# A two-layer hybrid trunk on one core: merges of both directions in one instruction, gates, router and down projection with operands swapped, ring slots released by their readers

## The edit

- **Merges.** U and DD change from (chunk, direction) to (direction, chunk) order. One COPY_PREDICATED writes both directions of a set (`both_ways`, `blocks`) where two did. From the second level on, `merge_d` reads PSUM (`BACK`) instead of `RS`, though it still waits for ACT's copy to `RS` (`back_sb`). At the first level the merges of U now come before those of DD; at levels 2 to 6 DD's sets 0 and 1 come before U's, and DD's set 2 after. ACT's wait for `d_merged` before the copy to `RS` is gone.
- **Gates.** `w16` is padded with zeros to 32 columns and becomes the stationary operand, `hT` moves, in three groups of up to 512 tokens. Input feature block k goes to output partitions 32(k%4) to 32(k%4)+31. ACT copies the groups to SBUF (`gate_rows`), and one matmul a tile with `quarter_sum` adds the four quarters and transposes them back.
- **Router.** The same with `wr` and one tile of tokens; the pipeline has one stage more (T+3 steps).
- **Down projection.** `hid` is stationary and the weights move: latents in 2 x 8 matmuls of 512 columns, then context in 8 x 4 matmuls of 256 columns, each output quarter j at partitions 32j to 32j+31 of one bank. The output needs no transposes back; `yeT`, `back` and ACT's 16 scalings are gone. G2 is spread over the partitions once a layer (`diag2`, into `g1b`) and DVE multiplies it in when it evicts, latents while PE works on context, then context. Context rows are gathered and scattered as 128 rows of 256 numbers (`xres_q`, `xnorm_q`) where there were 32 of 1024, and DVE writes the list of these rows after the top-k. The transposes of gathered context are 2 instead of 8.
- **Ring.** ACT releases the gate and up slots when it has seen the half's last product (`gu_ps`), DVE releases both down slots after the context output. PE's own waits are gone. Slot 4 was released halfway through the down projection, now at its end.

The diff, cut to its core:

```diff
-        def both_ways(pair_of, c, s):
-
-            view = pair_of[:, c, 0, :]
-            return bass.AP(view.tensor, view.offset, [view.ap[0], (2 * s, P // (2 * s)), (P + s, 2), (1, s)])
+        def both_ways(pair_of, a, b, s):
+
+            view = pair_of[:, 0, a:b, :]
+            return bass.AP(view.tensor, view.offset, [view.ap[0], (2 * s, (b - a) * P // (2 * s)), (N + s, 2), (1, s)])
+
+        def blocks(ap, s):
+            return ap.rearrange("p c n -> p (c n)").rearrange("p (a h n) -> p a h n", h=2, n=s)
...
-                        for k in range(KT):
-                            mm(ps[:, 7 * BANK + 16 * u:7 * BANK + 16 * u + 16], hT[:, k, P * u:P * u + P], w16[:, k, :],
-                               start=(k == 0), stop=(k == KT - 1))
+                        if t in GATE_TILES:
...
+                            for k in range(KT):
+                                j = k % 4
+                                last = mm(GATE_ROWS[g][32 * j:32 * j + 32, 0:b - a], w16[:, k, :], hT[:, k, a:b],
+                                          start=(k < 4), stop=(k >= 4))
+                            last.then_inc(gate_rows_ps, 1)
+                pe.wait_ge(gate_rows_sb, 3)
+                for u in range(T):
+                    mm(ps[:, 7 * BANK + 16 * u:7 * BANK + 16 * u + 16], gate_rows[:, P * u:P * u + P], quarter_sum,
+                       start=True, stop=True)
...
                         for k in range(KT):
-                            last = mm(ps[:, 6 * BANK:6 * BANK + EXPERTS], h2T[u % 2][:, k, :], wr[:, k, :],
-                                      start=(k == 0), stop=(k == KT - 1))
-                        last.then_inc(logits_ps, 1)
+                            j = k % 4
+                            last = mm(ps[32 * j:32 * j + 32, 6 * BANK:6 * BANK + P], wr[:, k, :], h2T[u % 2][:, k, :],
+                                      start=(k < 4), stop=(k >= 4))
+                        last.then_inc(logit_rows_ps, 1)
...
-                            if m % 4 == 3:
-                                pe.wait_ge(E["gu_ps"], m + 1)
-                                pe.sem_inc(ring_free[2 * half], 1)
-                                pe.sem_inc(ring_free[2 * half + 1], 1)
...
-                        for m in range(KT):
-                            half = m // 4
-                            if m % 4 == 0:
-                                arrived(4 + half)
-                            if m >= 2:
-                                pe.wait_ge(E["ye_ch"], 2 * (m - 1))
-                            at = (6 + m % 2) * BANK
+                        for half in range(2):
+                            arrived(4 + half)
+                            at = (6 + half) * BANK
                             for k in range(KT):
-                                last = mm(ps[:, at:at + CAP], slot(4 + half)[:, k, P * (m % 4):P * (m % 4) + P],
-                                          hid[:, k, :], start=(k == 0), stop=(k == KT - 1))
-                            last.then_inc(E["dn_ps"], 1)
-                            if m % 4 == 3:
-                                pe.wait_ge(E["dn_ps"], m + 1)
-                                pe.sem_inc(ring_free[4 + half], 1)
-                            if m >= 1:
-                                back(m - 1)
+                                last = mm(ps[:, at:at + BANK], hid[:, k, 0:CAPL], slot(4 + half)[:, k, :],
+                                          start=(k == 0), stop=(k == KT - 1))
+                        last.then_inc(E["ye_ps"], 1)
+                        for k in range(KT):
+                            for j in range(QUARTERS):
+                                at = QW * (j % 2)
+                                last = mm(ps[CAPC * j:CAPC * j + CAPC, 3 * BANK:3 * BANK + QW], hid[:, k, CAPL:CAP],
+                                          slot(4 + j // 2)[:, k, at:at + QW], start=(k == 0), stop=(k == KT - 1))
+                        last.then_inc(E["ye_ps"], 1)
...
                             act.wait_ge(back_ps, 3 * i + g + 1)
-                            if i:
-                                act.wait_ge(d_merged, 3 * i + g + 1)
                             f(RS[:, a:b], chunks(BACK[g])[:, 0:b - a], ACT.Copy).then_inc(back_sb, 1)
...
+                            if m % 4 == 3:
+                                act.sem_inc(ring_free[m // 4 * 2], 1)
+                                act.sem_inc(ring_free[m // 4 * 2 + 1], 1)
...
                     def merge_u(i, s, g, a, b):
                         dve.wait_ge(u_ps, 3 * i + g + 1)
-                        for h in range(2):
-                            last = v.copy_predicated(part(U[:, a:b, h], s, h), part(over(partner[i], b - a), s, h),
-                                                     part(chunks(PROD[g])[:, 0:b - a], s, h))
-                        last.then_inc(u_merged, 1)
+                        v.copy_predicated(both_ways(U, a, b, s), over(partner[i], b - a),
+                                          blocks(chunks(PROD[g])[:, 0:b - a], s)).then_inc(u_merged, 1)
...
-                        v.tensor_scalar(yeL[b], ps[:, 0:D], cur[:, b, 0:1], None, ALU.mult).then_inc(E["ye_sb"], 1)
+                        v.scalar_tensor_tensor(out=yeL[b], in0=ps[:, 6 * BANK:8 * BANK], scalar=cur[:, b, 0:1],
+                                               in1=g1b[:, 0, :], op0=ALU.mult, op1=ALU.mult).then_inc(E["ye_sb"], 1)
+                        dve.wait_ge(E["ye_ps"], 2)
+                        for half in range(2):
+                            dve.sem_inc(ring_free[4 + half], 1)
+                        v.scalar_tensor_tensor(out=yeC[b], in0=ps[:, 3 * BANK:3 * BANK + QW], scalar=cur[:, b, 1:2],
+                                               in1=g1b[:, 1, 0:QW], op0=ALU.mult, op1=ALU.mult).then_inc(E["ye_sb"], 1)
```

More of the change, by code:

```diff
@@ L825, in _ @@
                 yT3 = yT.rearrange("p (k n) -> p k n", k=KT)
-                for i in range(T + 2):
+                for i in range(T + 3):
                     if i < T:
@@ L1308, in _ @@
                         if i < 6:
-                            for g in (1, 2):
+                            for g in (range(2, 3) if i else range(3)):
                                 merge_d(i, s, g, *SETS[g])
```

187 lines of the change are left out of this document (108 added, 79 removed).

## What the kernel has to compute

```python
def trunk_layer(x, cond, s0, ...):
    sh1, sc1, g1, sh2, sc2, g2 = split(silu(cond) @ w_ada + b_ada)
    h = rms_norm(x, norm1_w) * (1 + sc1) + sh1
    x = x + g1 * parallel_mixers(h, s0, ...)[0]
    h = rms_norm(x, norm2_w) * (1 + sc2) + sh2
    return x + g2 * expert_choice_ffn(h, w_router, w_gate, w_up, w_down)

# in parallel_mixers: h @ w_in, whose columns hold q, k, v, z, 16 gate columns (beta and decay
# of 4 heads, 2 directions), a gated convolution and a Fourier branch.
# DeltaNet in chunks, both directions, per head:
    lmat = where(strict, (k * beta) @ k.T * decay, 0)
    sol = triangular_solve(lmat + eye, rhs, unit_diagonal=True)

def expert_choice_ffn(h, w_router, w_gate, w_up, w_down):
    aff = softmax(t @ w_router)                       # 16 experts
    top_w, top_i = top_k(aff.T, cap)                  # latents: 128 tokens each, context: 32
    hid = silu(xe @ w_gate) * (xe @ w_up)
    ye = (hid @ w_down) * top_w[..., None]
    out = zeros_like(t).at[top_i].add(ye)
```

## Where the time went without the edit

| | |
|---|---|
| median of 3 runs | 4424.92 us (4420.19 to 4425.79) |
| profiled execution | 4423.44 us, of it 4421.5 us span (first to last instruction) |
| PE matmul busy | 3990.9 us, 90% of the span |
| PE weight loads busy | 3222.2 us, 73% |
| DVE, ACT, POOL busy | 1300.1, 1032.3, 1316.2 us (29, 23, 30%) |
| mean granted TensorE clock | 0.952 of full speed |
| DMA | 614.91 MB, mean 139 GB/s |

### Its profile

The page is one execution under the profiler, slowest core; times in us unless marked ns, Lnnn a source line. Parts: engine busy times, 40 slices in busy tenths (PEclk is TensorE's granted clock), DMA queues, the critical chain, the costliest instruction groups (busy, mean ns, idle before and its releaser), DMA issues. The chain is left out here.

```text
span 4421.5 us, 56797 instructions
## 1 busy us (share of the span) xinstructions
PE 3990.9 (90%) x22911; PEld 3222.2 (73%) x22911; DVE 1300.1 (29%) x2754; ACT 1032.3 (23%) x2405; POOL 1316.2 (30%) x1080
## 2 busy tenths in 40 slices
PE   7998988989959999999978988988995899999996
PEld 4576675645549999999966675665543899999995
DVE  3366375401241011111026375472025011111012
ACT  2333333201301111111133333331122111111112
POOL 0548357200112222222208357460010222122221
PEclk7999999999979999999969999999997999999998
DMA  6011011014337777777431011111142577777774
GB/s 243 25 46 47 22 39 34 25 49 165 109 135 238 238 260 241 243 255 251 146 85 46 24 39 34 40 44 38 62 152 105 186 258 237 247 257 244 249 239 163
DMA packets 402728, 614.91 MB, mean 139 GB/s; under 512 B 15110, under 2 KB 167916, under 8 KB 402636
## 3 DMA queue, kind: packets, MB, share of 16 engines
q1 hardware_dynamic: 389980, 570.63, 37.8%
q0 software_dynamic: 12672, 43.26, 4.2%
HBM read 561.42 MB, written 53.48 MB: 139 GB/s over the span
## 5 line engine op out<-in xcount | busy, mean ns | idle before, releaser
L905 PE MATMUL ps<-area,ring 128*128 128x160 f32 x8192 | 1133.3, 300 | 27.4 <-DMA ring<-in_w_up_dram 27.4
L905 PEld LDWEIGHTS ps<-area,ring 128*128 128x128 f32 x8192 | 1118.9, 191 | 40.2 <-issue 39.1
L573 PE MATMUL ps<-ring 128*128 128x512 f32 (+1 forms) x1920 | 709.6, 530 | 31.9 <-DMA ring<-in_w_in_dram 22.5
L573 PEld LDWEIGHTS ps<-ring 128*128 128x128 f32 x1920 | 367.9, 193 | 365.6 <-issue 350.9
L938 PE MATMUL ps<-area,ring 128*128 128x160 f32 x4096 | 597.2, 300 | 0.0
L938 PEld LDWEIGHTS ps<-area,ring 128*128 128x128 f32 x4096 | 562.8, 190 | 4.2
L536 PE MATMUL ps<-cst,area 128*128 128x128 f32 (+3 forms) x2188 | 330.4, 286 | 193.1 <-DVE area L1444 77.1
L1609 POOL DMA_INDIRECT xres<-area,curi x64 | 95.6, 1493 | 1174.3 <-DVE area L1486 1164.6
L536 PEld LDWEIGHTS ps<-cst,area 128*128 128x128 f32 (+3 forms) x2188 | 255.8, 148 | 242.6 <-issue 81.8
L1480 DVE TENSOR_TENSOR area<-ps,area 128x160 f32<-128x160 f32 x256 | 83.1, 325 | 1051.1 <-ACT area L1136 1051.1
L1136 ACT ACTIVATE area<-ps 128x160 f32<-128x160 f32 x256 | 77.8, 304 | 1027.6 <-PE ps L905 1027.6
(11 more groups left out here) (237 smaller groups left out, 4435.9 us busy)
## 6 DMA issues: line engine op xcount, KB each, us to landing
ring<-in_w_gate_dram SPq DMA_DIRECT2D x64, 2048.0 KB, 7.8
ring<-in_w_up_dram SPq DMA_DIRECT2D x64, 2048.0 KB, 12.7
ring<-in_w_down_dram SPq DMA_DIRECT2D x64, 2048.0 KB, 8.7
ring<-in_w_ada_dram SPq DMA_DIRECT2D x64, 512.0 KB, 3.8
area<-xres SPq DMA_DIRECT2D x50, 512.0 KB, 4.2
ring<-in_w_in_dram SPq DMA_DIRECT2D x48, 512.0 KB, 6.1
area<-in_w_ada_dram SPq DMA_DIRECT2D x32, 512.0 KB, 13.7
xres<-area SPq DMA_DIRECT2D x28, 512.0 KB, 2.6
```

The costliest lines, as they stand in the source:

```text
L573: last = mm(dst[:, a:b], hw[:, j, k, :], hT[:, k, a:b], start=(k == 0), stop=(k == KT - 1))
L905: last = mm(ps[:, at:at + CAP], slot(2 * half + i)[:, k, P * (m % 4):P * (m % 4) + P], xeT[b][:, k, :], start=(k == 0), stop=(k == KT - 1))
```

## On the chip

Run time went down by 5.0%.

The changed kernel takes 4202.26 us (median of 4 runs, 4195.75 to 4204.26) where the kernel before took 4422.56 beside it (4 runs, 4420.1 to 4425.79). The ratio is 0.9499, its 95% interval 0.9482 to 0.9515: faster by 220 us. The forecast was 4320 us, its terms a sum of -110. The profiled execution has a span of 4199.7 us at a mean clock of 0.954.

A forecast was written before the change was run, and what follows sets the result against it. Experts were taken as bound by PE's instruction stream, inverses by PE and DVE in turn. Experts -32, inverses -60, router -12, gates -6 sum to -110 us from 4423.4: 4313, plus 5 and 1.5 gives 4320 us; range 4195 to 4395.

The forecast's parts named there:

- The context part: Expert's down projection: 64 instructions, two overlapping if starts keep program order, 6.9 us; one after another 13.8.
- rival 2: All four strips at once in the context part: -225 us in sum, 4200 us; chance 0.20.
- rival 1: Strips one by one in the context part: +5.9 us an expert, 4570 us; chance 0.17.
- The rest of the expert: Gate and up 35.3 us, transposes 1.0, latents 13.7, conditioning columns and loop 0.4, changes between array and strips 0.3.
- PE's own waits: Expert's gate and up: PE's two waits for its own result go, -1.1 us an expert.
- the ring: Weight slots in the expert loop: slot 4 comes free some 10 us later, covered by the next gate and up; costs nothing.
- The inverse: Eight heads, faster merges: -7.5 us a head, -60 us in all, between -32 and -80.
- Levels 2 to 6: Later levels of the inverse: PE sets the pace, 36.4 us with the way to the scan, from 42.9.
- The first level: Start of the inverse: DD's merges, still from SBUF, take about 7.5 us if one instruction shortens them, which gives 2 us.
- rival 3: Inverse merges stay slow, by scattered output or POOL: inverse -32, 4350 us; no chance of its own, included in the forecast's 0.52.
- Router: Logits of a tile, instructions in pairs: -0.6 us x 20 = -12 us; one by one +6.
- Gates: Gate stage: -3 us a layer, -6 together, new products 17 us in pairs; one by one +5 a layer.

The follow-up runs named there:

- e1: The changed kernel with an expert's context matmuls ordered a whole column strip before the next: 4448.68 us, ratio 1.0058.
- e5: The changed kernel with two k of a strip in turn in the context matmuls: 4203.79 us, ratio 0.9505.
- e9: The changed kernel with four k of a strip (eight instructions) in turn in the context matmuls: 4342.49 us, ratio 0.9822.
- e3: The kernel before with only the ring slots' release moved from PE to ACT: 4361.24 us, ratio 0.9863.
- e2: The kernel before with only the change of the merges, including the new order of U and DD: 4393.06 us, ratio 0.9931.
- e6: e4 with U's first-level merges as two instructions, one for each direction: 4151.43 us, ratio 0.9383.
- e4: The changed kernel with POOL's scan products held back until DVE has done the first level's merges: 4176.25 us, ratio 0.9445.
- e10: e7 without the hold on POOL: 4128.55 us, ratio 0.9337.
- e12: e11 without the hold on POOL: 4179.25 us, ratio 0.9451.
- e11: e7 with DD's first merges read out of SBUF again, without ACT's copy of LM: 4130.02 us, ratio 0.9339.
- e8: The kernel before with only gates and router changed: 4382.4 us, ratio 0.9906.
- e7: e6 with DD's first merges also in two instructions, out of PSUM, to which ACT copies LM: 4128.25 us, ratio 0.9333.

## Afterwards

### Why the prediction was wrong

**The context part, the step that failed.** "If starts keep program order, two instructions overlap, not four." They do not keep it. A strip takes instructions ahead (e1, e5, e9), so the second instruction of a float32 matmul waits on its own strip while the other three are served, and in the order j inside k no strip is ever full. 3.59 us where I took 6.9: 3.3 x 32 = 106 us. The condition was stated, but nothing of before bore on it. I let my belief in strict order decide between two bounds, and gave the case that came, all four at once (rival 2), a chance of 0.20. That rival 2's 4200 us is so near to the 4202 measured is luck: it took 60 off for the inverses, where 34 came, and 10 and 14 for gates and router, where 28 and 16 came. Strips one by one (rival 1, 4570) did not come either; e1 shows that its mechanism exists, with a loop order that the change did not choose, and is then worth 246 us.

**The rest of the expert.** Gate and up 34.86 (35.3 forecast), transposes 1.18 (1.0), latents 13.92 (13.7), conditioning columns 0.47 (0.4), no gap between full array and strips (0.3 allowed). Right to half a microsecond each, together 0.3 us too long. PE's own waits were worth 1.9 us, not 1.1; 0.4 of the rest is what gate and up came out too long by. The term: -147 where I had -32, 1.9 x 32 = 61 of it the waits (e3) and 86 the down projection and the transposes. ACT, DVE and `hid` made PE wait nowhere, as costed, and the ring for 5.1 us in all 32 experts together.

**The inverse: half of the term.** -34 in place of -60 (e2 alone -29 in all). Levels 2 to 6 with the way to the scan take 35.6 us (209.34 to 244.91), 36.4 forecast, and DD's sets out of PSUM 876 ns, under the 1 us expected. The first level failed, and by U. The merges of DD fell from 9.83 us (5.57 + 4.26) to 7.60, as the 7.5 of the forecast had it. Those of U nearly doubled, from 3.07 to 5.77, which I had not considered; all of DD's come 2.7 us later than forecast, and PE's first L702 waits, too, since a set of U takes 2.4 us. So the level grew by 2.6 us on average, where 1.0 of my 7.5 was to come off it; 2.1 of it at an equal clock, the rest at the lower clock of five heads. PE's waits for DVE are 35.5 + 23.3 us, and L708's lie in the first level, as said; below 30 in all they are not. This is rival 3 (-32) in its first half, scattered output, joined to rival 2; e6 shows it. Its other half, POOL, is real as well (e4: 18 us of the inverses), but 7.60 us for DD is with POOL in it, so it does not explain what was missed. e10 to e12 correct the reading of the earlier trace rows as well. I took 1317 against 526 ns for the price of a source in SBUF. It is the price of such a source while POOL works: e12 against e11 at the first level, and at the later ones the merges that begin between two of POOL's instructions take 0.43 us.

**Router and gates.** Router -16, forecast -12: 1.1 us a tile was forecast, 1132.87 to 1133.66 is 0.79, since the 16 instructions run by fours too. Gates -28 for the two layers, forecast -6: the products take 8.2 us in layer 1 (16 in 3.54, 16 in 3.59, 16 in 1.07 us), where pairs would have taken 17. Some 9 us a layer can thus be the same failed step, if all of them stand in PE's way; no run here separates them from the other terms of the stage, and 4 us stay without a term. What e8 gives for both, -41, is near 16 + 28.

**Sum.** The failed step costs 106 in the experts, up to 18 in the gates and 4 in the router: 128 us too little taken off. The other terms of the expert, 0.3 us x 32, are 9 more, and the rest of the gates 4. The inverse goes the other way by 26, and so do the stretches between the inverses, less what the end of the program gained, by 3. 110 + 128 + 9 + 4 - 26 - 3 = 222, and the spans differ by 221.8. The range, 4195 to 4395, holds the time, and its sign was right.

### To carry to other kernels

Where small matmuls share the array by column strips, change the strip with every matmul or two in program order: the same work took 3.6 us so and 11.4 us strip by strip. Before two copies are merged into one instruction, look at the innermost run of its output: where it was one element, one instruction took 1.9 us a set on average and two took 1.0; at the levels with longer runs one took 0.88 us on average for DD's sets of 512, and two of 256 out of PSUM take 1.05. And where DVE would have both mask and source in SBUF, take the source from PSUM or keep POOL quiet. With the edits of e10 or e11 this kernel takes 4128 to 4130 us, 72 to 74 us under the changed kernel and some 292 under the one before; e7 and e10 do not differ, so the hold on POOL can be left out where ACT copies LM to PSUM.

### What I had not expected of the hardware

- By the starts in four orders of the program, each column strip takes up to four instructions of its own, and starts across strips leave program order; 64 float32 instructions over all 128 rows took 3.59 us on four strips, where one by one they would take 13.8: 3.85 times as long. The Trainium skill, "TensorEngine Tiling (Array Packing)", Overview, says up to 4 times; the trace agrees.
- Four in turn on one strip cost 0.1 us a block of 64 (3.67), eight 4.5, sixteen 7.8.
- Three COPY_PREDICATED out of PSUM (512, 256 and 512 elements, jumping between two places at each) took 5.77 us, and the same work in six of every second element 3.0 us, with POOL quiet or not.
- DVE and POOL together: six merges of DD took 3.1 us with one of the two causes removed, 7.9 with neither, and in the kernel before a merge of 256 out of SBUF that began while a POOL instruction ran ended a median 0.30 us after it.
